# Expert layer of a streaming encoder: one gather of joined u and v rows, against two gathers with v rows by token

## What was changed

The host no longer joins the tables. GpSimd issues two gathers a slot, each with rows of 4 KB: u rows with the token on the partition, as before, into a ring of 6; and v rows into a ring of 6 of their own, 68 slots later. A v gather takes the 64 experts of half a tile's slots for two tokens, with the slot on the partition; for that the router's VectorE part transposes the index table in blocks of 32x32. Gelu, gate and the transposition of the coefficients are done once for 64 slots. ScalarE writes the 64 columns of coefficients into a zeroed matrix `spread` in which token j's block of 32 columns is zero but for column j, and TensorE sums a pair of v gathers by eight products of a 64x32 block with 64 rows of 512 columns, on eight parts of the array. VectorE sums no v rows any more. A tile's end comes 70 slots later in the order of the streams. The diff, cut to its core:

```diff
 SLOTS = [NSLOT] * NT + [NSLOT // 4]
-RING = 7
-DIAGS = 4
+U_RING, V_RING = 6, 6
+HALF = NSLOT // 2
 HELD = FRONT
-LAG = 3
-BEHIND = 2
+AFTER = 4
+LAG = 2
+DONE = HALF + AFTER + LAG
 ROUTE_FROM, ROUTE_STEP, ROUTE_LONG = 4, 30.5, 52.5
 PROJECT_AT, DELTA_AT, ATTEND_AT, ROUTE_AT = 115, 221, 334, 477
...
+SHARES = [(r, h, slice(64 * r, 64 * r + 64), slice(64 * h, 64 * h + 64)) for h in range(2) for r in range(2)]
...
+def summed_at(k):
+    return k + HALF + AFTER
...
+        yield at(115)
+        dve.wait_ge(r["idx_ready"], q + 1)
+        if rt >= HELD:
+            dve.wait_ge(self.experts.f["v_used"], self.experts.pairs_to(rt - HELD))
+        of = g["idx"][:, rt % HELD, :].rearrange("p (f b k) -> p f b k", f=2, b=2)
+        for a in range(4):
+            for b in range(2):
+                last = dve.transpose(g["idxT"][32 * (a // 2 * 2 + b):32 * (a // 2 * 2 + b) + 32, rt % HELD, :, a % 2 * 32:a % 2 * 32 + 32],
+                                     of[32 * a:32 * a + 32, :, b, :])
+        last.then_inc(r["idxT_ready"], 1)
...
+    def place(self, k):
+        t = min(k // NSLOT, NT)
+        i = k - number(t, 0)
+        if group(t):
+            return t, 0, i
+        return t, i // HALF, i % 2 * 32 + i % HALF // 2
...
-        def gather(c):
+        def gather_u(c):
             t, n = (NT, c - number(NT, 0)) if c >= number(NT, 0) else divmod(c, NSLOT)
             if n == 0 and group(t):
                 pool.wait_ge(f["packed"], 16 * 8)
             elif n == 0:
                 pool.wait_ge(r["idx_ready"], t + 1)
             at = g["idx_s"][:, n:n + 1] if group(t) else idx[:, t % HELD, n:n + 1]
-            self.v_free(pool, c - RING)
-            pool.indirect_dma_start(out=g["uvbuf"][:, c % RING, :], out_offset=None, in_=d["peer_uv"],
-                                    in_offset=bass.IndirectOffsetOnAxis(ap=at, axis=0)).then_inc(self.uv_in[c % RING], 16)
+            some(pool, f["dotted"], c - U_RING + 1)
+            pool.indirect_dma_start(out=g["ubuf"][:, c % U_RING, :], out_offset=None, in_=d["peer_u"][0],
+                                    in_offset=bass.IndirectOffsetOnAxis(ap=at, axis=0)).then_inc(self.u_in[c % U_RING], 16)
+        def gather_v(k):
+            t, half, m = self.place(k)
+            if k == number(t, 0):
+                if group(t):
+                    pool.wait_ge(f["idxT_s"], 1)
+                else:
+                    pool.wait_ge(r["idxT_ready"], t + 1)
+            at = g["idxT_s"][:, m:m + 1] if group(t) else g["idxT"][:, t % HELD, half, m:m + 1]
+            some(pool, f["v_used"], (k - V_RING) // 2 + 1)
+            pool.indirect_dma_start(out=g["vbuf"][:, k % V_RING, :], out_offset=None, in_=d["peer_v"][0],
+                                    in_offset=bass.IndirectOffsetOnAxis(ap=at, axis=0)).then_inc(self.v_in[k % V_RING], 16)
+        def gather(n):
+            if n < self.total:
+                gather_u(n)
+            if n >= HALF + AFTER:
+                gather_v(n - HALF - AFTER)
...
-        def diagonal(n):
-            c = number(t, lo + n)
-            of = slice(lo + n, lo + n + 1)
-            by = g["gate_s"][:, of] if group(t) else g["gate"][:, t % HELD, of]
-            act.wait_ge(f["dotted"], c + 1)
-            act.activation(g["acts"][:, of], g["dots"][:, of], ACT.Gelu).then_inc(f["gelu"], 1)
-            act.wait_ge(f["gelu"], c + 1)
-            act.activation(g["coef"][:, of], g["acts"][:, of], ACT.Copy, scale=by).then_inc(f["coef"], 1)
-            if not on_dve(c):
-                at = self.on_pe(c) - 1
-                act.wait_ge(f["coef"], c + 1)
-                if at == 0:
-                    act.wait_ge(f["ident2"], 1)
-                some(act, f["v_used"], at - DIAGS + 1)
-                act.activation(g["diag"][:, at % DIAGS, :], g["ident2"][:, :], ACT.Copy, scale=g["coef"][:, of]).then_inc(f["diag"], 1)
...
+        def gelus():
+            for n, (t, half) in enumerate(halves()):
+                end, count = half_end(t, half), SLOTS[t] if group(t) else HALF
+                yield end
+                act.wait_ge(f["dotted"], end)
+                some(act, f["coef"], n)
+                act.activation(g["acts"][:, 0:count], g["dots"][:, half * HALF:half * HALF + count], ACT.Gelu).then_inc(f["gelu"], 1)
+        def spreads():
+            for n, (t, half) in enumerate(halves()):
+                yield half_end(t, half) + AFTER + LAG - 0.5
+                act.wait_ge(f["turned"], n + 1)
+                some(act, f["v_used"], n * HALF // 2)
+                if n == 0:
+                    act.wait_ge(f["zeroed"], 1)
+                columns = g["spread"][:, :, :].rearrange("p m c -> p (m c)").rearrange("p (g x) -> p g x", g=2)[:, :, 0:32 * 32:33]
+                if group(t):
+                    last = act.activation(columns[:, 0, :], g["coefT"][:, 0:LS], ACT.Copy)
+                else:
+                    last = act.activation(columns, g["coefT"][:, :].rearrange("p (g j) -> p g j", g=2), ACT.Copy)
+                last.then_inc(f["spread"], 1)
...
-        def weighted(n):
-            n = lo + n
-            c = number(t, n)
-            if on_dve(c):
-                return
-            at = self.on_pe(c)
-            pe.wait_ge(f["diag"], at)
-            pe.wait_ge(self.uv_in[c % RING], 16 * (c // RING + 1))
-            if n == 0:
-                some(pe, f["taken"], t)
-            for r, h, tokens, out in QUARTERS:
-                last = pe.matmul(PS[out, r, :], g["diag"][tokens, (at - 1) % DIAGS, :], g["uvbuf"][tokens, c % RING, D + h * 512:D + (h + 1) * 512],
-                                 start=(n == 0), stop=(n == SLOTS[t] - 1 and not rows))
-            if n == SLOTS[t] - 1 and rows:
-                pe.wait_ge(f["summed"], self.on_dve(c))
-                for r, h, tokens, out in QUARTERS:
-                    last = pe.matmul(PS[out, r, :], g["ident2"][tokens, :], g["yacc"][tokens, h * 512:(h + 1) * 512], start=False, stop=True)
-            last.then_inc(f["v_used"], 1)
...
-        def weighted(n):
-            c = number(t, n)
-            dve.wait_ge(f["coef"], c + 1)
-            dve.wait_ge(self.uv_in[c % RING], 16 * (c // RING + 1))
-            some(dve, f["summed"], self.on_dve(c) - 1)
-            rows, by = g["uvbuf"][:, c % RING, D:2 * D], g["coef"][:, n:n + 1]
-            if any(on_dve(number(t, x)) for x in range(n)):
-                dve.scalar_tensor_tensor(g["yacc"][:, :], rows, by, g["yacc"][:, :], ALU.mult, ALU.add).then_inc(f["summed"], 1)
-            else:
-                some(dve, f["square"], t)
-                dve.tensor_scalar(g["yacc"][:, :], rows, by, None, ALU.mult).then_inc(f["summed"], 1)
...
+        def sums():
+            for k in range(0, self.total, 2):
+                yield summed_at(k + 1) + LAG
+                t, half, m = self.place(k)
+                if k % HALF == 0:
+                    pe.wait_ge(f["spread"], nth[t, half] + 1)
+                if k == number(t, 0):
+                    some(pe, f["taken"], t)
+                for x in (k, k + 1):
+                    pe.wait_ge(self.v_in[x % V_RING], 16 * (x // V_RING + 1))
+                if group(t):
+                    for x in (m, m + 1):
+                        for h in range(2):
+                            last = pe.matmul(PS[64 * h:64 * h + LS, 0, :], g["spread"][:, x, :], g["vbuf"][:, (k + x - m) % V_RING, h * 512:(h + 1) * 512],
+                                             start=(x == 0), stop=(x == SLOTS[NT] - 1))
+                else:
+                    for x, turn in ((m, 0), (m + 32, 1)):
+                        for r, h, rows, _ in SHARES:
+                            out = 64 * h + 32 * turn
+                            last = pe.matmul(PS[out:out + 32, r, :], g["spread"][rows, x, :], g["vbuf"][rows, (k + turn) % V_RING, h * 512:(h + 1) * 512],
+                                             start=(half == 0 and m == 0), stop=(half == 1 and m == 31))
+                last.then_inc(f["v_used"], 1)
+        weave(Between(None, 0), sums(), woven)
...
+            dve.wait_ge(self.u_in[c % U_RING], 16 * (c // U_RING + 1))
+            dve.scalar_tensor_tensor(g["ubuf"][:, c % U_RING, :], g["ubuf"][:, c % U_RING, :], 1.0, h2, ALU.mult, ALU.mult,
+                                     accum_out=g["dots"][:, n:n + 1]).then_inc(f["dotted"], 1)
...
+        def coefficients():
+            for n, (t, half) in enumerate(halves()):
+                yield half_end(t, half) + 1.5
+                dve.wait_ge(f["gelu"], n + 1)
+                if group(t):
+                    dve.wait_ge(f["packed"], 16 * 8)
+                    count, by = SLOTS[t], g["gate_s"][:, :]
+                else:
+                    dve.wait_ge(self.r["gate_ready"], t + 1)
+                    count, by = HALF, g["gate"][:, t % HELD, half * HALF:(half + 1) * HALF]
+                dve.tensor_tensor(g["coef"][:, 0:count], g["acts"][:, 0:count], by, ALU.mult).then_inc(f["coef"], 1)
```

(157 more changed lines are left out.)

73 lines of the change are left out of this document (27 added, 46 removed).

## The program it belongs to

```python
# for the tokens xb of one block; eidx and gate come from top-k over product keys
        gate = jax.nn.softmax(top_s, axis=-1)
        u = jnp.take(u_tab, eidx, axis=0)
        act = jax.nn.gelu(jnp.einsum('thkd,td->thk', u, xb).astype(F32), approximate=False)
        coef = (gate * act).astype(xb.dtype)
        vv = jnp.take(v_tab, eidx, axis=0)
        return jnp.einsum('thk,thkd->td', coef, vv)
```

## Baseline

| What | Before |
|---|---|
| median of runs | 3946.88 us |
| span of the profiled execution | 3936.0 us |
| PE / DVE / ACT / POOL busy | 2827.2 / 2461.3 / 1515.0 / 1202.4 us |
| DMA, whole span | 1303.86 MB, mean 331 GB/s |
| first gather starts | 709.7 us |
| DMA share of the chain that ended last | 32% (PE 25%, DVE 13%, ACT 6%) |

### One profiled run, no edit

The page is one execution under the profiler, slowest core; times in us unless marked ns, Lnnn a source line. Parts: engine busy times, 40 slices in busy tenths (PEclk is TensorE's granted clock), DMA queues, the critical chain, the costliest instruction groups (busy, mean ns, idle before and its releaser), DMA issues.

```text
span 3936.0 us, 44810 instructions
## 1 busy us (share of the span) xinstructions
PE 2827.2 (72%) x14811; PEld 1309.3 (33%) x14811; DVE 2461.3 (63%) x5383; ACT 1515.0 (38%) x4412; POOL 1202.4 (31%) x1160
## 2 busy tenths in 40 slices
PE   7989688378769876874577766487677667668665
PEld 2437444244245423551233334041132124114110
DVE  0336345479879557885777675756656756755664
ACT  2223232234347324543465442433443343343333
POOL 0003100233444323333322232333433333333342
PEclk9999799688789888996788887586677678668766
DMA  9233332899999799889987889899999999999997
GB/s 354 104 140 112 123 139 84 319 374 351 383 387 394 309 349 383 302 319 355 372 303 266 295 337 363 337 417 415 421 413 413 421 416 413 422 421 418 413 385 308
DMA packets 235103, 1303.86 MB, mean 331 GB/s; under 512 B 25862, under 2 KB 30238, under 8 KB 98683
## 3 DMA queue, kind: packets, MB, share of 16 engines
q0 software_dynamic: 156016, 1120.64, 71.1%
q1 hardware_dynamic: 75146, 170.27, 11.7%
q10 hardware_dynamic: 3712, 10.09, 0.7%
HBM read 1270.18 MB, written 35.05 MB: 332 GB/s over the span
## 4 chain that ended last, share of the span: by engine, by line
DMA 32%; PE 25%; DVE 13%; ACT 6%; issue 4%; POOL 1%; SPq 1%; another core or an unknown queue 0%; DVEq 0%; ACTq 0%; POOLq 0%
DMA uvbuf<-in_peer_uv,idx 26%; PE PS L2193 9%; DVE uvbuf L2230 6%; PE PS L1815 4%; PE PS L2550 4%; DMA uvbuf<-in_peer_uv,idx_s 2%; PE PS L1490 2%; DMA wq<-in_peer_wq 1%; DVE yacc L2216 1%; PE PS L2547 1%; PE PS L1801 1%; PE PS L1462 1%; DMA ckeys<-rest_scratch 1%; POOL uvbuf L2059 1%; ACT dots L2132 1%
## 5 line engine op out<-in xcount | busy, mean ns | idle before, releaser
L2059 POOL DMA_INDIRECT uvbuf<-in_peer_uv,idx x1024 | 1096.3, 1071 | 1988.2 <-PE PS L2193 1697.8
L2193 PE MATMUL PS<-uvbuf,diag 64*64 64x512 f32 x7240 | 1259.5, 792 | 488.6 <-ACT diag L2139 463.4
L2230 DVE SCALAR_TENSOR_TENSOR uvbuf<-uvbuf,PS 128x1024 f32<-128x1024 f32 x544 | 664.2, 1221 | 531.0 <-DMA uvbuf<-in_peer_uv,idx 475.4
L2230 DVE SCALAR_TENSOR_TENSOR uvbuf<-uvbuf,h2e 128x1024 f32<-128x1024 f32 x512 | 621.4, 1220 | 298.8 <-DMA uvbuf<-in_peer_uv,idx 297.6
L2130 ACT ACTIVATE dots<-dots 128x1 f32<-128x1 f32 x1056 | 213.5, 202 | 1509.9 <-DVE uvbuf L2230 1507.9
L2193 PEld LDWEIGHTS PS<-uvbuf,diag 64*64 64x64 f32 x7240 | 242.1, 161 | 1221.7 <-ACT diag L2139 1031.4
L1815 PEld LDWEIGHTS PS<-h2T,wq 128*128 128x128 f32 x2304 | 289.9, 200 | 211.8 <-issue 166.9
L1815 PE MATMUL PS<-h2T,wq 128*128 128x128 f32 x2304 | 328.5, 293 | 42.8 <-ACT h2T L1755 22.8
L2139 ACT ACTIVATE diag<-ident,dots 128x64 f32<-128x64 f32 x905 | 314.8, 348 | 49.0 <-PE PS L2193 19.6
L2132 ACT ACTIVATE dots<-dots,gate 128x1 f32<-128x1 f32 x1024 | 301.2, 294 | 33.3
L483 PE MATMUL PS<-w_in_sb,hT 128*128 128x512 f32 (+1 forms) x512 | 202.1, 553 | 3.7 <-DVE hT L508 2.7
(11 more groups left out here) (446 smaller groups left out, 3234.4 us busy)
## 6 DMA issues: line engine op xcount, KB each, us to landing
wq<-in_peer_wq SPq DMA_DIRECT2D x12, 2048.0 KB, 36.5
uvbuf<-in_peer_uv,idx POOLq DMA_INDIRECT x1024, 11.3
w_in_sb<-in_w_in SPq DMA_DIRECT2D x7, 2048.0 KB, 18.5
wst<-in_w_in SPq DMA_DIRECT2D x7, 2048.0 KB, 27.1
wada<-in_w_ada SPq DMA_DIRECT2D x5, 2048.0 KB, 14.6
wq<-in_w_ada SPq DMA_DIRECT2D x5, 2048.0 KB, 10.8
sh<-pre_scratch SPq DMA_DIRECT2D x12, 768.0 KB, 5.7
wout<-in_w_out SPq DMA_DIRECT2D x2, 4096.0 KB, 24.3
```

What stands on the lines that cost most here:

```text
L2059: pool.indirect_dma_start(out=g["uvbuf"][:, c % RING, :], out_offset=None, in_=d["peer_uv"], in_offset=bass.IndirectOffsetOnAxis(ap=at, ax ...
L2193: last = pe.matmul(PS[out, r, :], g["diag"][tokens, (at - 1) % DIAGS, :], g["uvbuf"][tokens, c % RING, D + h * 512:D + (h + 1) * 512], sta ...
L2230: dve.scalar_tensor_tensor(g["uvbuf"][:, c % RING, 0:D], g["uvbuf"][:, c % RING, 0:D], 1.0, h2, ALU.mult, ALU.mult, accum_out=g["dots"][:, ...
```

## Measured

New time over old: 1.0187, so slower.

The kernel after takes 4022.1 us (median of 4 runs, 4015.95 to 4024.89) against 3946.7 us (median of 4): a ratio of 1.0187, 95% interval 1.0173 to 1.0202. It is 75 us slower, where 60 us less had been predicted. The profiled execution spans 4022.9 us.

What follows compares the result with a forecast made beforehand. One stream of 1056 gathers, bound late by transfers at 415 GB/s and held up by waits from 1300 to 2500 us. About 120 us back, against 45 for rows and 15 for the lag: net 60 less, 3885 us, range 3770 to 4010.

Steps and rivals of the forecast that it cites:

- the price of the split: Over the gather stream: 45 us lost to rows of 4 KB, and nothing for GpSimd's doubled gathers.
- GpSimd's second gather: GpSimd's issuing in each slot: two gathers at 0.94 us are 1.9 us, inside 2.5, so no cost.
- The 4 KB rows: Gather stream: a fixed cost per row gives 4% at most, 100 us over the stream; 45 us taken.
- The lag between u and v: First 68 slots gather u alone, paced by VectorE, and last 68 v alone: about 15 us lost.
- About 120 us back, as hops get shorter: From 1300 to 2500 us, DMA share 0.86: 250 us to be had at 415 GB/s, about 120 expected back.
- The products: TensorE's sums of v rows: eight products side by side take about as long per pair of slots as four per slot.
- The way to the other side: 4 KB rows cost their full 4% wherever DMA is saturated, woven chains give back only 50 us: ends near 4010 us.

## Looking back

### Why the prediction was wrong

**The main cause.** Replacing one gather of 128 rows of 8 KB by two of 128 rows of 4 KB costs 117 us by itself: the kernel before with only that split took 4065.5 us, against 3948.6 beside it (ratio 1.0297, 1.0272 to 1.0322). The rest of the change without its lag gives 98 us back: the summing of v rows by token on eight parts of the array, Gelu and coefficients once per half tile, and u and v rows in rings of their own. This is the kernel after with the v gathers 4 slots behind the u gathers and not 68, whose sums take the coefficients of the half tile before; it took 3967.5 us. The lag of half a tile takes 54 us (4022.1 us). 117 - 98 + 54 = 73 us, and the change measured 75 against its own executions of the kernel before. The three are steps from one kernel to the next, so they add up by construction; taken in another order their sizes could differ.

**The step that failed: the price of the split.** The prediction put 45 us for the rows of 4 KB and nothing for GpSimd's second gather, because two gathers at 0.94 us are 1.9 us a slot, inside the 2.5 that a slot took. Together that is 45 us, and the split measured 117.

**GpSimd's second gather was not free.** The 1.9 us took the instruction's length for GpSimd's step. From one gather to the next it is 1.24 us in the traces, 0.94 us of instruction and 0.30 us of issue, so two are 2.49 us, against the 2.55 us that a slot took before in the late stretch (slots 576 to 896). That leaves next to nothing to make up a gap with. Before, GpSimd had idled 605 of 1000 us waiting for buffers and could refill them at 1.24 us a slot after a stall; after, it waits 59. With rows of 8 KB, one gather a slot and fills by GpSimd of a tile that nobody reads, which stretch its step to 2.47 us, the kernel before took 55 us more (ratio 1.0135, 1.0113 to 1.0158), and its late pace went from 2.55 to 2.62 us a slot. With the step at 2.33 us it was 26 us more. In the kernel after, by the records of the packets, the step is not what sets the late pace: fewer than 16 packets, one for each DMA engine, are under way in 2.1% of the time from 2600 to 3600 us, as before, while the fills made it 6.6%. So the transfers wait no more there than they did before. What the step costs in the kernel after where other stages are woven in was not tried.

**The step could be read before.** The trace of the kernel before has the issue gap where buffers are free, at the start of the sample tile:

```profile
3822.60 0.98 POOL L2059 DMA_INDIRECT uvbuf<-in_peer_uv,idx_s  x1 [0.30 <-issue]
3823.88 0.94 POOL L2059 DMA_INDIRECT uvbuf<-in_peer_uv,idx_s  x1 [0.31 <-issue]
3825.13 0.94 POOL L2059 DMA_INDIRECT uvbuf<-in_peer_uv,idx_s  x1 [0.30 <-issue]
```

**The 4 KB rows: the bound was nearly right, the share of it that was taken was not.** The prediction worked out 4% for a row of 4 KB from the 2 KB rows at the start, 100 us at most, and took 45 without a reason for less than half. Packets measured 164.2 ns against 316.0 for 8 KB, 3.9%. The late pace, where by the packets the transfers bind before and after, went from 2.548 to 2.625 us a slot, 3.0%; from that an estimate for all 1056 slots is 81 us, if the transfers set the pace everywhere. So at least 36 of the split's 117 us would come from the second gather, from GpSimd's step or from the later landing of the second half of a slot. The step alone made 55. No run has rows of 4 KB without the second gather, so how the 117 us divide stays open.

The Trainium skill, page "DMA: Bandwidth & Descriptors", section "Why small descriptors are slow (HBM only)", states a fixed overhead of about 3 cycles per packet beside one cycle per 32 bytes; an estimate from it is 262 cycles for two of 4 KB against 259 for one of 8 KB, 1.2%. The measured 3.9% of the packets and 3.0% of the pace are larger, and the measurement decides. The Trainium skill, page "DMA: Bandwidth & Descriptors", section "Measured (HBM→SBUF, 128 partitions, SWDGE, issued from GpSimd)", has the rule to batch DMAs to 1 MiB or more for at least 75% of peak. This case agrees in the direction only: halving gathers of 1 MB cost 117 us at equal bytes, but gathers of 0.5 MB with several under way still moved 405 GB/s late, against 417 before.

**The lag between u and v, forecast at about 15 us.** It was 54 us. The prediction named VectorE as the pace of the fill, but did not price it: with the woven routing VectorE was busy 86 of 87 us while 205 GB/s moved, where with v rows in between 376 moved. With the v gathers 4 slots behind instead of 68 the kernel took 54 us less; with 100 slots it took 42 us more. By equal bytes the fill is 61 us; the middle gives 16 back, and the drain, at 303 GB/s, costs 12.

**About 120 us back, as hops get shorter.** This held in kind, and nearly in size when it is counted from the split: 98 us between the split alone and the same split with the rest of the change and no lag. The largest part falls where attention is woven in: from slot 334 to slot 477 the first took 553 us (1883.6 to 2436.6), the second 501 us (1848.7 to 2349.7). The products were forecast rightly too: the eight of a pair took 1.16 us and the four of one slot 1.13 before, both at a granted clock of 1.0, the 2.4 GHz level. Each product is two instructions (start us, length us, what; the kernel before, then the kernel after):

```profile
3837.98 1.13 PE PS L2193 x8
```

```profile
3890.97 1.16 PE PS L2225 x16
```

The Trainium skill, page "TensorEngine Tiling (Array Packing)", section "Available Configurations", lists 64x32 as 8 tiles; the trace agrees, eight taking the time of four. Whether it was ScalarE's freed steps, VectorE's freed sums or the shorter products that shortened the woven stages was not tried.

**The way to the other side** that was named, 4 KB rows at their full price and only 50 us back, ended near the measured time (4010 us) by another sum, which is partly luck: the rows' price was nearly full, but GpSimd's second gather and the lag were not in it.

### What to carry to other kernels

Price an engine that issues transfers by the distance from one issue to the next while it waits for nothing, not by the instruction's length, and compare that with the time the transfer itself takes: where the two are nearly equal, stalls can hardly be made up (here a step of 2.47 us beside slots of 2.55 cost 55 us). Cutting each gather into two halves doubles that step at equal bytes and adds the rows' fixed cost, so a scheme that needs it must bring more than the split costs; the split can be tried alone first, with none of the scheme behind it. A lag between two streams that share a bandwidth costs a fill and a drain, and the fill's price is set by whatever engine paces the first stream alone. And before two limits that lie close together are told apart by the pace, look whether the transfers wait: a pace of 2.62 us a slot came about in two kernels for two reasons.

### What the runs showed of the hardware

- A gather by indirect DMA kept GpSimd as long whatever its rows: 0.94 us for 128 rows of 8 KB, 0.94 us for 128 rows of 4 KB, 0.89 us for 64 rows of 8 KB, and 0.30 us more before the next one.
- With two gathers of 4 KB rows a slot 405 GB/s were moved from 2600 to 3600 us, with one of 8 KB rows 417, and with fewer than 16 packets under way in 2.1% of the time in both.
- A DMA share of 1.00 stood beside 415 to 417 GB/s where transfers had to wait for buffers only, and beside 406 GB/s where GpSimd paced them by fills that move nothing: there the mean packet of 8 KB took 321.5 ns, not 316.0, and the median 311, not 312.
- Gathers into 64 partitions each, in pairs with the same indices, had packets of 8 KB at 550 ns and 241 GB/s from 2500 to 3700 us. Whether the half of the partitions or the doubled rows do it was not tried.
